# First expert block of a decoder step gathered by one-hot products, with two weight loads and a down product moved

**Profile.** How to read it: one execution, slowest core, us unless ns; L and a number is a source line. 1 busy time by engine, 2 the same in 40 slices (tenths; PEclk the granted TensorE clock), 3 DMA queues, 4 the chain that set the end, 5 groups by cost and what they waited for, 6 DMA issues and landing times.

```text
span 763.4 us, 11152 instructions
## 1 busy us (share of the span) xinstructions
PE 737.3 (97%) x4239; PEld 463.6 (61%) x4239; DVE 410.7 (54%) x950; ACT 205.7 (27%) x419; POOL 170.1 (22%) x193
## 2 busy tenths in 40 slices
PE   7999999999999999997999999999999999999986
PEld 6444465688756557885888544656555555555542
DVE  4124499998999998610354234885332222222235
ACT  5012353216467676002000011222111111111112
POOL 2031020230000000074400003463333333333210
PEclk9999999999999999998999999999999999999998
DMA  8973064113265375453232842359999999999988
GB/s 338 424 258 97 0 223 157 57 68 116 109 219 224 111 246 202 144 181 118 83 112 93 328 185 125 140 209 356 425 421 424 429 423 423 427 424 422 426 340 331
DMA packets 29673, 187.72 MB, mean 246 GB/s; under 512 B 7296, under 2 KB 8384, under 8 KB 18224
## 3 DMA queue, kind: packets, MB, share of 16 engines
q1 hardware_dynamic: 19168, 164.98, 53.9%
q0 software_dynamic: 9536, 19.72, 7.8%
q10 hardware_dynamic: 912, 2.26, 0.8%
HBM read 180.89 MB, written 16.13 MB: 258 GB/s over the span
## 4 chain that ended last, share of the span: by engine, by line
PE 75%; DMA 9%; DVE 9%; issue 3%; ACT 2%; SPq 1%; POOL 1%; DVEq 0%; POOLq 0%; ACTq 0%
PE psum L842 23%; PE psum L1334 14%; PE psum L809 12%; PE psum L1348 7%; DMA arena<-in_experts 5%; DMA arena<-in_stream 3%; PE psum L754 3%; PE psum L1327 2%; PE psum L675 2%; DVE arena L2350 1%; DVE arena L2348 1%; DVE arena L2349 1%; PE psum L658 1%; PE psum L1341 1%; PE psum L940 1%
## 5 line engine op out<-in xcount | busy, mean ns | idle before, releaser
L842 PE MATMUL psum<-hT,ring 128*128 128x260 f32 x640 | 146.5, 388 | 5.7 <-issue 3.5
L842 PEld LDWEIGHTS psum<-hT,ring 128*128 128x128 f32 x640 | 122.1, 192 | 29.5 <-issue 8.2
L1829 ACT ACTIVATE arena<-psum 128x512 f32<-128x512 f32 (+10 forms) x127 | 68.0, 571 | 227.5 <-PE psum L658 50.9
L809 PE MATMUL psum<-ring,hT 128*128 128x512 f32 (+1 forms) x256 | 93.1, 517 | 0.0
L809 PEld LDWEIGHTS psum<-ring,hT 128*128 128x128 f32 x256 | 47.4, 190 | 41.8 <-issue 32.6
L1334 PE MATMUL psum<-ring,arena 128*64 128x256 f32 x608 | 69.0, 379 | 2.2 <-DMA ring<-in_experts 1.4
L1348 PE MATMUL psum<-arena 128*64 128x512 f32 x280 | 67.8, 605 | 1.4 <-issue 1.4
L1761 POOL DMA_INDIRECT expert_rows<-arena,router x34 | 34.4, 1012 | 139.9 <-DVE arena L2850 127.6
L1334 PEld LDWEIGHTS psum<-ring,arena 128*64 128x64 f32 x608 | 43.8, 137 | 31.3 <-issue 10.1
L2843 DVE COPY arena<-psum 128x128 f32<-128x128 f32 x35 | 10.2, 291 | 95.3 <-PE psum L1341 83.7
L842 PE MATMUL psum<-arena,ring 128*128 128x260 f32 x256 | 58.9, 386 | 0.0
(11 more groups left out here) (402 smaller groups left out, 960.8 us busy)
## 6 DMA issues: line engine op xcount, KB each, us to landing
ring<-in_stream SPq DMA_DIRECT2D x20, 2048.0 KB, 8.9
ring<-in_experts SPq DMA_DIRECT2D x16, 2048.0 KB
arena<-in_experts SPq DMA_DIRECT2D x32, 1024.0 KB
arena<-in_experts SPq DMA_DIRECT2D x11, 2048.0 KB
hT<-in_experts SPq DMA_DIRECT2D x5, 2048.0 KB
ring<-expert_rows SPq DMA_DIRECT2D x8, 512.0 KB, 7.2
ring<-in_stream SPq DMA_DIRECT2D x2, 1280.0 KB, 6.3
arena<-in_x_prompt SPq DMA_DIRECT2D x4, 512.0 KB, 5.3
```

The source lines that it names most:

```text
L809: mm = pe.matmul(psum[:, b, 0:width], hT[:, k, t * P:(t + 1) * P], w[:, k, :], start=(k == 0), stop=(k == KD - 1))
L842: mm = pe.matmul(psum[:, b0 + s, 0:HALF], w[:, k, f * P:(f + 1) * P], rhs[:, k, s * HALF:(s + 1) * HALF], start=(first and k == 0), stop=( ...
L1829: ins = act.activation(out, in_, func, scale=scale)
```

**Old kernel.**

| | before |
|---|---|
| time, median of 3 runs | 767.02 us (766.34 to 768.71) |
| profiled execution: time, span | 765.12 us, 763.4 us |
| TensorE busy | 737.3 us, 97% of the span |
| VectorE busy | 410.7 us, 54% |
| ScalarE busy | 205.7 us, 27% |
| GpSimd busy | 170.1 us, 22% |
| moved by DMA | 187.72 MB, mean 246 GB/s |

**Reference program.**

```python
x = x + gate1 * merge_branches(attn, gm, ...)            # 520 rows of 1024
h = rms_norm(x, norm_ffn_g) * (1 + scale2) + shift2
g_logits = h @ w_rg + b_rg                               # 4 groups
g_sel, g_w = argmax(g_logits), softmax(g_logits)[g_sel]
top_p, top_i = top_k(softmax((h @ w_re + b_re)[g_sel]), 2)   # 2 of the 8 experts in the group
gate = g_w * top_p / sum(top_p)
for e in range(32):                                      # D_EXPERT = 256
    out += gate[:, e] * (silu(h @ w_gate[e]) * (h @ w_up[e])) @ w_down[e]
y = x + gate2 * out
```

**Change tried.** Block 0's rows are no longer gathered. For each tile a one-hot matrix of the tokens whose expert is expert 0 (times their rstd) multiplies the residual rows `x2` (`first_rows`); another product (`first_samples`) brings the decode rows and the shift. Both are combined with the scale on VectorE, into the transposed block, eight pieces that `gate_up` waits for one by one. Block 0's `down` goes ahead of block 1's `gate_up`. The gate and up weights of blocks 4 and 5 are issued earlier and in halves; the down weights of position 6 right behind its gate and up weights. The last tile is transposed and multiplied by the router in halves. VectorE multiplies by scale and adds the shift; GpSimd adds no shift. Three groups of filling products are dropped, and some small tables move to other places.

```diff
+        first_hot = [gains[:, SB * t:SB * t + SB] for t in range(NT - 1)] + [stat[:, 88:88 + SB]]
+        slot_order = C("iota")[:, 1:SB + 1].rearrange("p (a j m) -> p a m j", a=2, j=4)
...
+            def wide_spread(b):
+                banks.begin(pe, "adaP", b)
+                for h in range(2):
+                    banks.wait_drained(pe, ("ada", 10 + h))
+                    mm = pe.matmul(psum[SB * h:SB * h + SB, b, :], C("sel_p")[:, 0:SB], late_G[6 + h], start=True, stop=True,
+                                   tile_position=(0, SB * h))
+                banks.filled(mm, "adaP")
...
+            def x2_transposes(i, halves=(0, 1)):
                 n, t = ROUTE[i]
-                src = x2[0:n, t] if t < NT else t2[1][0:n]
-                if t < NT:
-                    pe.wait_ge(x2_ready, i + 1)
-                else:
-                    pe.wait_ge(t2_ready, i + 1)
-                for j in range(2):
+                src = x2[0:n, t] if t < NT else normed_s
+                eye = ident[0:n, 0:n] if t < NT else ident[s_rows, s_rows]
+                for j in halves:
+                    if t < NT and halves == (0,):
+                        pe.wait_ge(x2_half, T5)
+                    elif t < NT:
+                        pe.wait_ge(x2_ready, i + 1)
+                    else:
+                        pe.wait_ge(t2_ready, i + 1)
                     banks.begin(pe, ("x2T", t, j), 4 + j)
                     for k in range(4):
                         mm = pe.transpose(psum[:, 4 + j, k * n:(k + 1) * n], src[:, (4 * j + k) * P:(4 * j + k + 1) * P],
-                                          ident[0:n, 0:n])
+                                          eye)
                     banks.filled(mm, ("x2T", t, j))
...
+            def first_samples(*ks):
+
+                if ks[0] == 0:
+                    pe.wait_ge(*first_hot_ready(1))
+                    pe.wait_ge(t2_ready, 2)
+                    banks.begin(pe, "first_s", 0)
+                for k in ks:
+                    f = 4 * (k % 2) + k // 2
+                    mm = pe.matmul(psum[:, 0, k * SB:(k + 1) * SB], x2[HD:P, NT, f * P:(f + 1) * P], first_hot_s[HD:P],
+                                   start=True, stop=True)
+                if ks[-1] == KD - 1:
+                    banks.filled(mm, "first_s")
+
+            def first_rows(t):
+
+                pe.wait_ge(*first_hot_ready(ROUTE.index((P, t))))
+                if t == 0:
+                    banks.begin(pe, "first", 1)
+                for h in range(2):
+                    mm = pe.matmul(psum[SB * h:SB * h + SB, 1, :], first_hot[t], x2[:, t, 512 * h:512 * h + 512],
+                                   start=(t == 0), stop=(t == NT - 1), tile_position=(0, SB * h))
+                if t == NT - 1:
+                    banks.filled(mm, "first")
...
+                        (3, [step(places, 2), step(router_logits, 3), lambda: x2_transposes(4, (0,))]),
+                        (5, [lambda: first_samples(*range(KD)), step(pick_sums, 2), step(gate_sums, 1)]))
             places(3)
+            router_logits(4, (0,))
+            x2_transposes(4, (1,))
+            wide_spread(1)
+            router_logits(4, (1,))
+            pick_sums(3)
             gate_sums(2)
-            x2_transposes(4)
-            pick_sums(3)
-
-            router_logits(4)
-            wide_spread(10, 0)
-            samples_spread(10, 2, 1)
-            wide_spread(11, 5)
+            first_rows(0)
+            first_rows(1)
+            first_rows(2)
             places(4)
             pe.wait_ge(chosen_ready, T5 + 1)
             banks.begin(pe, "counts", 6)
             pe.matmul(psum[0:NE, 6, 0:NE], C("ones")[:, 0:NE], so_far[:, T5 - 1, :], start=True, stop=True)
             banks.filled(pe.matmul(psum[0:NE, 6, NE:NE + 1], so_far[:, T5 - 1, :], C("ones")[:, 0:1], start=True, stop=True),
                          "counts")
-            keep_busy("idle5", 4, 3)
+            samples_spread(10, 2, 5)
+            first_rows(NT - 1)
             pick_sums(4)
-            keep_busy("idle6", 4, 2)
+
+            banks.wait_drained(pe, "first")
+            banks.wait_drained(pe, "first_s")
+            for c in range(4):
+                mm = pe.transpose(psum[:, 0, c * P:(c + 1) * P], y_rows[:, 1, c * P:(c + 1) * P], ident)
+            mm.then_inc(xT_full, 1)
...
+            def gate_up(p, w, full, first=False):
                 for k in range(KD):
+                    if first:
+                        pe.wait_ge(*first_xT(k))
...
-            gate_sums(3)
-            gate_sums(4)
-            keep_busy("idle7", 6, 16)
-            for name in ("order", "tables", ("adaP", 10), ("adaP", 11), ("adaS", 10)):
-                banks.wait_drained(pe, name)
-            pe.wait_ge(x_got[0], 16)
-            x_transposes(0, 0, xT_full)
-
             for b in range(N_SCATTERED + 1):
                 p = b % 2
                 if b < N_SCATTERED:
                     pos, _, first, _ = BLOCKS[b]
                     if first:
-                        pe.wait_ge(gu_got[pos % BUFFERS], 16 * (pos // BUFFERS + 1))
-                    pe.wait_ge(xT_out, b + 1)
+                        pe.wait_ge(*gate_up_got(pos))
+                    if b >= 1:
+                        pe.wait_ge(xT_out, b)
                     if b >= 2:
                         pe.wait_ge(hidden_done, b - 1)
                     if b == 3:
                         over_items()
-                    gate_up(p, w_gu[pos % BUFFERS], gu_full)
-                    if b == 0:
-                        gate_items()
-                        over_code()
-                    elif b == 2:
+                    gate_up(p, w_gu[pos % BUFFERS], gu_full, first=(b == 0))
+                    if b == 2:
                         over_sums()
-                if b >= 1:
+                if b == 0:
+                    gate_sums(3)
+                    gate_sums(4)
+                    for name in ("order", "tables", ("adaS", 10)):
+                        banks.wait_drained(pe, name)
+                    pe.wait_ge(hidden_done, 1)
+                    hidden_transposes(0, hT_full)
+                elif b >= 2:
...
                     x_transposes(1 - p, rows, xT_full)
-                if b >= 1:
+                if b == 0:
+                    gate_items()
+                    pe.wait_ge(dn_got[0], 16)
+                    pe.wait_ge(hT_out, 1)
+                    down(0, w_dn[0], y_full)
+                    over_code()
...
+            def load_by_halves(k):
+                for h in range(2):
+                    cols = slice(GU // 2 * h, GU // 2 * h + GU // 2)
+                    sp.dma_start(w_gu[k].rearrange("p k n -> p (k n)")[:, cols], expert_src(k)[:, cols]).then_inc(gu_got[k], 16)
...
             load_gate_up(3, 3, gu_got[3])
-            sp.wait_ge(t2_stored[0], 16 * 3)
-            load_gate_up(4, 4, gu_got[4])
-            sp.wait_ge(items_ready, 1)
-            sp.wait_ge(exp_ready2, T5)
-            banks.wait_full(sp, ("adaP", 11))
-            sp.wait_ge(x_got[0], 16)
+            load_by_halves(4)
+            banks.wait_full(sp, ("adaS", 10))
+            sp.wait_ge(best_ready, T5)
+            sp.wait_ge(t2_ready, T5)
+            load_by_halves(5)
             banks.wait_drained(sp, "order")
-            banks.wait_full(sp, "gate_sums")
-            load_gate_up(5, 5, gu_got[5])
...
+                if pos == FIRST:
+                    next_down(pos, expert)
+                elif FIRST + 1 < pos < LAST_POS:
...
-            def shifted(i):
-                n, t = ROUTE[i]
-                out = t2[i % 2][0:n]
-                pool.wait_ge(scaled2, i + 1)
-                pool.tensor_tensor(out, out, mod2["shift2"][t == NT][0:n], ALU.add).then_inc(t2_ready, 1)
...
-            for b in range(X_BUFFERS):
+            for b in range(1, X_BUFFERS + 1):
                 gather(b)
...
+            banks.wait_full(act, ("logits", NT - 1))
+            evac("adaP", [(gate2_h, psum[:, 1, :])])
+            evac("first_s", [(x_T[:, 0], psum[:, 0, :].rearrange("p (k n) -> p k n", k=KD))])
+            exponents(4)
+            evac(("adaS", 10), [(gate2_s[0:NS, 512 * g:512 * g + 512], psum[32 * g:32 * g + NS, 5, :]) for g in range(2)])
+            evac("first", [(y_rows[:, 1, :], psum[:, 1, :])])
             t2_store(4)
...
-            act.wait_ge(tables_ready, 1)
-            evac("gate_sums", [(gate_table[0:NE], spread_dim(psum[0:NE, 7, 0:P].rearrange("p (h n) -> p h n", h=2), 2, 2))])
-            act.wait_ge(xT_full, 1)
-            x_out(0, xT_out)
...
-            def second_norm(i):
-                n, t = ROUTE[i]
-                out = t2[i % 2][0:n]
-                dve.wait_ge(rstd2_ready, i + 1)
+            def second_scale(i):
+                t = ROUTE[i][1]
                 if i >= 2:
                     dve.wait_ge(t2_stored[i % 2], 16 * (i // 2))
```

(120 more changed lines are left out.)

23 lines of the change are left out of this document (5 added, 18 removed).

**Forecast.** The prediction took the expert weight stream's full start as the bound: 2 us from an earlier block 1 plus 2.4 us from earlier down weights, together 4.4 us, giving 762.6 us, range 759.0 to 767.2.

**After the run.** Change in run time: +1.3%.

The changed kernel takes 777.26 us (median of 9 runs, 775.11 to 789.0) against 767.35 us for the kernel before, measured beside it (10 runs): a ratio of 1.0127 with a 95% interval of 1.0095 to 1.0158, so about 9.7 us slower. The ratio leaves out the run of 789.0 us, which like the profiled execution (787.34 us, span 785.6 us) is in a slower state.

What follows compares the result with a forecast made beforehand.

Steps and rivals of the forecast that it cites:

- What bounds the kernel: Whole kernel: the expert weight stream sets the end; the gain is only what brings its full start forward.
- the time of block 1: Block 1's product: ends near 529.4 us, 2 us earlier, despite about 1.5 us of VectorE work put ahead.
- strongest way to a slower kernel: Before block 1: delayed tables and a gather queued behind early loads start it 5 us later; 769.6 us; slower 0.13.
- an early block 1 and early loads together: Weight stream: block 1's product ends 2 us earlier, while block 5's weights already go out near 513.5 us.
- block 0: Block 0's product: without a gather, runs from about 515.5 to 519.3 us, five to six us earlier.
- The third term: Weight stream: block 6's down weights, 1 MB, go out ahead of block 7's, worth 2.4 us.
- Taking the shift from GpSimd: VectorE: removes stalls like the 1.70 us compare, adds a 1,024-column multiply per tile; counted as even.

**Why the prediction was wrong.**

The main cause of the slowdown is that block 1 gets its rows late, because the weights that the change asks for early stand in their way. In the changed kernel the store of the last tile's rows takes 5.8 us instead of 2.6, the gather of block 1 about 8.2 us, where block 0's took at most 3.5 before; TensorE idles 8 us and goes on at half clock, and the load of position 7 (the eighth expert's weights) and the full stream behind it start late. With the gate and up loads of positions 5 and 6 held until block 1's rows had landed, and nothing else changed, the kernel took 770.25 us instead of 777.26: of the 9.7 us lost, about 6.3 by the ratios (1.0127 to 1.0045) hang on these loads.

What bounds the kernel was read rightly: the end follows the time at which the weight stream becomes full, reckoned as the issue of position 7's load less what had been delivered since position 5, or as the issue of position 5's load where the stream is full from there. Over six executions of changed kernels the span grew with it, from 1.9 us for a start as early as before to 22.2 us for one 21.3 us later; a seventh, with 56 filling products in TensorE's wait for block 1's rows, was 15.2 us longer for a start 9.5 us later.

The step that failed is the time of block 1. The forecast had its product end near 529.4 us, 2 us earlier than before, counting 1.5 us more of VectorE work and nothing for a slower store or gather. But in the kernel before the store and the first gather, block 0's, ran in gaps of the stream: it issued position 4's load only when the store had landed, position 5's only after the first gathered rows had, and position 6's after block 0. The change released position 5's load with the store itself and position 6's just ahead of block 1's gather, and I took their earlier issue as pure gain. It also issues the store later, 11.4 us after the last projection product in place of 7.2, since the last tile is normalised behind its slots; the price of that alone was not measured. In the changed program with 30 filling products put into that wait, whose execution had no long stretch at half clock ahead of block 0, the rows were there at 533.5 us and the product ended at 540.9 us, at full clock; the changed kernel adds up to 5.2 us to that, the difference of 12.6 and 7.4 us between rows and end of product. The forecast named the queueing of the gather as its strongest way to a slower kernel, but priced block 1 at 5 us late and left out the store and the clock. The old kernel had bridged its own wait for the gather with filling products (3.84 us from 515.89 on); the change drops them, and the wait came back behind block 0.

The forecast also counted an early block 1 and early loads together. With the two loads held and, besides, the extra work between the last tile's products taken out, block 1's product did end at 528.9 us and position 7's load went out at 529.09, 2.3 us earlier than before. Still the kernel took 768.38 us, no less than before (ratio 1.0035): position 5's load then goes out at 521.48, 1.5 us later than before, and by the rate of 425 GB/s the 5 MB asked for from there on are not delivered before 533.8 us.

That the three kinds of transfers meet is also what the Trainium skill says (DMA: Bandwidth & Descriptors, "Issuing engines are not separate DMA queues"): DMAs from the scalar, sync and GpSimd engines run on the same 16 engines and interleave. The traces agree: beside weights from the sync engine a store from ScalarE took 5.8 us instead of 2.6 and a gather from GpSimd 8.2 us instead of 3.5.

The second error is block 0. The forecast had its product begin at 515.5 us; in the execution with 30 filling products it began at 520.53, only 0.75 us before the old 521.28. The leg that the change shortens did shorten as forecast: from the end of the last tile's projection to block 0's product it was 19.2 us (502.1 to 521.28) and is 13.3 us (507.3 to 520.5). But the projection ends 5.2 us later. I did not count that the one-hot products of the decode rows (2.0 us) and half of the last tile's transposes (0.6 us) were put between that tile's own products; a short stretch at half clock came on top. In the five executions with this work, other than the profiled one of the changed kernel, the projection ended between 504.9 and 508.4 us. With seven of the eight decode products left out, the transposes put behind and the two loads held, it ended at 502.4 us, about as before the change, and block 0's product began at 516.55; the median was 768.38 us, against 770.25 us with the loads held alone, or 0.8 us less by the ratios, within overlapping intervals. So this part is shown in the trace and not in the time. The last product of the projection before, on which the 502.1 us rests:

```profile
500.12 1.98 PE L1233 MATMUL psum<-ring,hT 128*128 128x512 f32 x4
```

The third term, 2.4 us for position 6's down weights going out ahead of position 7's load, was a wash. The down product that frees them stands ahead of block 1's product and delays it by about 2 us; in the changed kernel it also stands behind block 1's transposes, so that these weights too waited for the rows. With the order of before put back in the kernel with held loads, the ratio was 1.0037 (1.0020 to 1.0053), against 1.0045 (1.0023 to 1.0066).

Taking the shift from GpSimd was counted as even, and nothing speaks against it: the 1.70 us compare took 0.23 us, a 1,024-column multiply of 1.2 us per tile came in, and with the last tile's extra work taken out the projection ended when it did before. No run puts the shift back alone, so its own price is not shown.

Open is what remains of the loss when the loads are held and the last tile's extra work is taken out: 0.35% (0.13 to 0.56%). In its profile the stream is full from the same time as before, and the span is still 1.9 us longer; 1.0 us of that is there at the start of the last gate and up product (740.36 against 739.36 us), the rest comes behind it. The clock's share in the time is open too: with the clock kept full by 30 filling products the median was 773.8 us, but the ratio 1.0123 (1.0049 to 1.0197) does not part it from the changed kernel's. And no run tries the store earlier, with the loads where the change puts them.

**What to carry to other kernels.**

Before a large load is moved earlier, list the small transfers in flight in the stretch it moves into, and which product waits for them: a load that nobody needs yet can cost more there than it saves in the queue, as the two loads did here. Where blocks follow each other, price the second block's inputs as well as the first's: here block 0 began up to 4.7 us earlier than before (516.55 against 521.28) and nothing was gained. Work put between the products of a stage delays that stage's last product and what waits for it: here it was 2.6 us of work, seen in the traces and not clearly in the time.

**What the runs showed of the hardware.**

The 0.5 MB store was issued 0.06 us ahead of a 2 MB load, at 527.39 us, and still landed only after 5.8 us; alone it took 2.6 us. In these 5.8 us all DMA together moved 1.8 MB (305 GB/s), less than the 2.6 MB of store and load: being issued first did not spare the store, though it landed before the load was through.

Behind an idle stretch of 3.43 us TensorE went on at half clock: the transposes took 1.12 us instead of 0.66, and the down product 3.68 us instead of 1.94. Behind filling products and 1.08 us of idle time in the same place it went on at full clock. The Trainium skill (TensorE: Matmul & The Clock Gate, Part 1) says that idleness throttles the array and activity releases it; the rows agree, block 1's product, which begins 6.8 us behind the end of the 8.08 us wait, taking 5.81 us instead of 3.67.

A filling product of 128 by 128 in float32 took 0.228 us at full clock (12.77 us for 56), as two records of 0.114 us each.
